# Hybrid decoder step on eight cores: key weights in two groups of heads, two tables transferred later, and the softmax stage on four strips in two halves of the heads

## The chip, the cores and the metric

The kernel runs on all 8 NeuronCores of one Trainium2 chip, one program per core. Each core has a TensorE (matmuls, written PE in the profile; PEld is its weight load), a VectorE (DVE), a ScalarE (ACT), a GpSimd (POOL), and SyncE (SP), which here issues the transfers. The cores 0 to 3 lie on one die, 4 to 7 on the other. The metric is the time on the device in microseconds of the slowest core, the median of several runs. Lower is better.

## The reference

One layer of a decoder that runs a retention branch and a multi-head latent attention (MLA) branch side by side, merges them by sigmoid gates, and ends in a squared-ReLU MLP. There is one prompt of 16 learned and 512 new tokens, and eight running sequences with one new token each and 4096 past tokens in a paged cache. The model width is 1024, retention has 4 heads (keys 128, values 256), MLA has 8 heads with a latent of 256, rotary parts of 32 and a page size of 128. Cut to what matters here:

```python
rq, rk, rv, rg, qa, ckv, kr, gr, gm = split_cols(rms_norm(h, norm_mix) @ w_in)
rq = rotary(rq, pos); rk = rotary(rk, pos) * RET_DK ** -0.5
q = rms_norm(rotary_part(rms_norm(qa, g_qa) @ w_qb), g_qn)
c = rms_norm(ckv, g_kva); kr = rotary(kr, pos)
# MLA, prompt:   k = rms_norm([c @ w_uk, kr], g_kn);  s = q . k * scale, masked to earlier tokens
#                p = softmax(s);  latent = p @ c;  o = latent @ w_uv
# MLA, new token: the same over 32 pages of the cache and the token itself
r = (silu(rg) * rms_norm(o_ret)) @ w_ret_o
m = o_mla @ w_mla_o
h = h + (sigmoid(gr) * r + sigmoid(gm) * m) @ w_out
u = relu(rms_norm(h, norm_ffn) @ w_up);  return h + (u * u) @ w_down
```

## The kernel before, in words

Each core computes 66 rows: 64 tokens of the prompt, and the new token of one sequence in two rows (OWN = 66). Keys and latents are needed for all 530 tokens (T), which lie in NT = 5 strips (TILES) of up to 128 tokens. Matrix products that matter for accuracy run in three terms: each operand is split into a high and a low part, and `tile` (L408) issues high x high, low x high and high x low for every block of 128 of the contraction (L416 to L418).

**The ring of weights.** All weights come as 68 tiles (STREAM, L81 to L92) of at most 128 x 2048 values, in the order kv, rk, qa, rq, qb, rv, rg, gr, gm, branch, out, MLP; G[name] is the first tile of a name: rk is 2, qa 4, rq 6, qb 8, rv 10, rg 14, branch 26, out 32, and the MLP begins at 36. SP issues the fetches in this order (`Ring.fetch`, L162), each behind a wait for the tile that last used its slot. There are four slots, and from tile 30 on (`late`) three more, which lie where the pages were and are free when the page latents are done. ScalarE makes the high part (`split_hi`, L172, written S(g) in the code) and VectorE the low part (`split_lo`, L177, L(g)), and TensorE counts `used` up when a tile is done. Every engine executes its instructions in the order in which they are written.

**The start.** SP issues the first four tiles, the inputs x_t and x_tok, the page table, then krot, the rest of consts, uk and decay (L1570 to L1586), and then the ring. TensorE multiplies by kv (L424 to L434) and then by the key weights rk: for each of the two tiles it goes through the four heads, so that the first head is complete when the second tile is half begun (L436 to L453). ScalarE evicts a head's two halves (`keys_out`), GpSimd and VectorE rotate them with krot (`rotate`, L1146). uk is first read by L490, decay by L1210. Four engines wait for all three of krot, uk and decay together: TensorE at L482, ScalarE at L959, GpSimd at L1500, VectorE at L1145, ahead of `norms` and `rotate`.

**The pages.** The list WORK has the first eight tiles of the gates (`gate`, tiles 14 to 21) and, between them, the 32 pages of the cache: each is turned, split, and multiplied by the key weights. ScalarE starts with `page_hi(0)` and S(16) (L1000, L1001).

**The softmax stage.** The list SOFT sets the order: for each strip t the scores of all heads for the core's own tokens (`prompt_scores`, L663), the last of the page work ("rope"), the gates 8 to 11 (tiles 22 to 25) and the maximum of the new token. A strip's scores take two banks, one for each half f of the heads; two strips share the four banks, and strip t waits until VectorE has taken strip t-2 out (L668). VectorE multiplies them by the keys' norms into `scores` (L1330), GpSimd adds the mask (L1561). After the list, in this order: the latents of the pages for the new token (`new_latent`, L700, 33 products, which are two matmul instructions each; output 8 x 256 in one bank) in three parts; between them the transposes of the prompt's maxima (L710), made by one reduction over the strips (L1362), the transposes of the retention output (L717), and the spreading of the maxima (L722). VectorE subtracts them (L1371), ScalarE takes one exponential over everything (L1032), VectorE sums (L1382); TensorE forms the prompt's latents (L732) and the sums over partitions (L737), and VectorE takes the reciprocal (L1386) and multiplies (L1391). Then come the output products: `ret_out` and `mla_out` (tiles 26 to 31), whose first is at L755, `out` (32 to 35) and the MLP.

## Time and profile before

| | us |
|---|---|
| three runs, median (lowest to highest) | 414.31 (412.81 to 414.46) |
| the profiled execution | 416.51 |
| its span on the slowest core (core 3) | 414.7 |
| spans of the eight cores | 405.3 to 414.7 |
| PE busy | 386.1 (93%) |
| DVE busy | 300.9 (73%) |
| ACT busy | 227.1 (55%) |
| POOL busy | 48.4 (12%) |
| weight and data transfers | 84.43 MB, mean 204 GB/s |

The profile page has the busy time of each engine; the span in slices; the queues of the transfers; the chain of waits, which goes back from the last instruction to what released it; the costliest groups of instructions; and the issues of the transfers. The profiled execution is one run and is 1.8 us longer than its span. A busy PE is not a PE at its peak, since matmuls are pipelined. In a row of instructions, "[14.65 <-DMA x]" says that the engine stood idle for 14.65 us before it and that the transfer x ended this.

### The profile page before, as it was taken

How to read it: one execution, taken by the hardware profiler on the slowest of the kernel's cores; microseconds unless marked ns; L12 is line 12 of the kernel's file. 1: busy time of each engine (PE TensorE's matmuls, PEld its weight loads, DVE VectorE, ACT ScalarE, POOL GpSimd, SP SyncE). 2: the span in 40 equal slices, each digit the busy share in tenths (PEclk: the TensorE clock that was granted, in tenths of full speed). 3: DMA queues.
4: the chain of work that ended last, by engine and by line, in shares of the span. 5: the costliest groups of instructions: out<-in, count | busy, mean ns of one | idle time of the engine just before them, and what ended most of it. 6: DMA issues, size and time to landing. Idle time of an engine off the chain costs nothing.

```text
span 414.7 us, 5564 instructions; the slowest of 8 cores (405.3 to 414.7 us)
## 1 busy us (share of the span) xinstructions
PE 386.1 (93%) x2136; PEld 279.1 (67%) x2136; DVE 300.9 (73%) x401; ACT 227.1 (55%) x326; POOL 48.4 (12%) x60
## 2 busy tenths in 40 slices
PE   0899978997999899999999998999988999999996
PEld 0899964486899688878885544566544665666563
DVE  3640999989454867787777867657979988887873
ACT  2666457463345676656662362206557676676670
POOL 0001271460050600000001420000000000000000
PEclk9989999889998999999999999999899888898988
DMA  7999456293068893622220541266998999999920
GB/s 178 338 305 303 158 166 169 85 259 112 2 161 286 304 298 99 224 100 104 103 104 1 202 135 69 83 222 215 322 324 282 307 329 330 341 346 341 328 84 26
DMA packets 13965, 84.43 MB, mean 204 GB/s; under 512 B 2012, under 2 KB 2158, under 8 KB 5746
## 3 DMA queue, kind: packets, MB, share of 16 engines
q1 hardware_dynamic: 12786, 79.35, 58.3%
q0 software_dynamic: 1152, 4.72, 3.7%
q8 instruction: 17, 0.28, 0.3%
q14 instruction: 10, 0.08, 0.1%
HBM read 83.10 MB, written 0.95 MB: 203 GB/s over the span
## 4 chain that ended last, share of the span: by engine, by line
PE 70%; DVE 13%; DMA 9%; SPq 3%; issue 2%; ACT 2%; POOL 0%; ACTq 0%; DVEq 0%
PE pair L416 13%; PE pair L418 12%; PE pair L417 12%; DMA decay<-in_decay 7%; PE pair L403 4%; PE pair L405 3%; PE pair L404 3%; DVE ring_lo L177 3%; PE pair L700 3%; PE pair L732 2%; PE pair L490 2%; PE pair L671 2%; DMA ring_raw<-in_w_rg 2%; PE pair L605 1%; ACT ring_hi L172 1%
## 5 line engine op out<-in xcount | busy, mean ns | idle before, releaser
L177 DVE TENSOR_TENSOR ring_lo<-ring_raw,ring_hi 128x2048 fp32r<-128x2048 f32 (+2 forms) x68 | 152.9, 2252 | 47.8 <-ACT ring_hi L172 45.8
L172 ACT ACTIVATE ring_hi<-ring_raw 128x2048 fp32r<-128x2048 f32 (+2 forms) x68 | 126.3, 1858 | 66.7 <-PE pair L418 52.6
L403 PE MATMUL pair<-wq_hi,page_t_hi 128*128 128x260 f32 x128 | 38.1, 298 | 0.0
L405 PE MATMUL pair<-wq_lo,page_t_hi 128*128 128x260 f32 x128 | 36.2, 283 | 0.0
L404 PE MATMUL pair<-wq_hi,page_t_lo 128*128 128x260 f32 x128 | 36.2, 283 | 0.0
L1011 ACT ACTIVATE k_squares<-pair 128x512 f32<-128x512 f32 x32 | 19.1, 598 | 27.9 <-PE pair L405 21.4
L416 PE MATMUL pair<-ring_hi,own_x_hi 128*66 128x512 f32 (+1 forms) x64 | 25.8, 403 | 4.4 <-DVE ring_lo L177 4.4
L1313 DVE TENSOR_REDUCE page_ssq<-k_squares 128x8 f32<-128x512 f32 x32 | 21.8, 683 | 10.5 <-ACT k_squares L1011 10.5
L416 PE MATMUL pair<-ring_hi,h_t_hi 128*66 128x512 f32 x64 | 26.6, 415 | 2.1 <-DVE h_t_lo L1444 2.1
L416 PE MATMUL pair<-ring_hi,u_t_hi 128*66 128x512 f32 x64 | 27.1, 424 | 0.0
L417 PE MATMUL pair<-ring_hi,u_t_lo 128*66 128x512 f32 x64 | 27.1, 424 | 0.0
L418 PE MATMUL pair<-ring_lo,u_t_hi 128*66 128x512 f32 x64 | 27.1, 423 | 0.0
L418 PE MATMUL pair<-ring_lo,h_t_hi 128*66 128x512 f32 x64 | 26.2, 410 | 0.0
L417 PE MATMUL pair<-ring_hi,h_t_lo 128*66 128x512 f32 x64 | 26.2, 409 | 0.0
L417 PE MATMUL pair<-ring_hi,own_x_lo 128*66 128x512 f32 (+1 forms) x64 | 24.9, 389 | 0.0
L418 PE MATMUL pair<-ring_lo,own_x_hi 128*66 128x512 f32 (+1 forms) x64 | 24.8, 388 | 0.0
L403 PEld LDWEIGHTS pair<-wq_hi,page_t_hi 128*128 128x128 f32 x128 | 24.1, 189 | 0.7
L404 PEld LDWEIGHTS pair<-wq_hi,page_t_lo 128*128 128x128 f32 x128 | 24.2, 189 | 0.3
L405 PEld LDWEIGHTS pair<-wq_lo,page_t_hi 128*128 128x128 f32 x128 | 24.1, 188 | 0.0
L430 PE MATMUL pair<-ring_hi,x_hi 128*128 128x288 f32 (+1 forms) x40 | 13.1, 328 | 11.5 <-DVE x_lo L1108 11.5
L448 PE MATMUL pair<-x_lo,ring_hi 128*128 128x266 f32 (+1 forms) x64 | 18.6, 290 | 0.0
L447 PE MATMUL pair<-x_hi,ring_hi 128*128 128x266 f32 (+1 forms) x64 | 18.5, 290 | 0.0
(315 smaller groups left out, 824.8 us busy)
## 6 DMA issues: line engine op xcount, KB each, us to landing
ring_raw<-in_w_up SPq DMA_DIRECT2D x16, 1024.0 KB, 7.1
ring_raw<-in_w_down SPq DMA_DIRECT2D x16, 1024.0 KB, 7.7
ring_raw<-in_w_rv SPq DMA_DIRECT2D x4, 1024.0 KB, 6.9
ring_raw<-in_w_rg SPq DMA_DIRECT2D x4, 1024.0 KB, 7.4
ring_raw<-in_w_gr SPq DMA_DIRECT2D x4, 1024.0 KB, 6.4
ring_raw<-in_w_gm SPq DMA_DIRECT2D x4, 1024.0 KB, 5.0
ring_raw<-in_w_ro SPq DMA_DIRECT2D x4, 1024.0 KB, 5.0
ring_raw<-in_w_out SPq DMA_DIRECT2D x4, 1024.0 KB, 4.8
```

What stands on the lines that cost most here:

```text
L172: self.nc.scalar.activation(self.high[g % self.HI][:, 0:k * c], self.raw[self.slot[g]][:, 0:k * c], ACT.Copy).then_inc(self.hi_done, 1)
L177: self.nc.vector.tensor_tensor(self.low[self.slot[g]][:, 0:k * c], self.raw[self.slot[g]][:, 0:k * c], self.high[g % self.HI][:, 0:k * c]. ...
L403: mm(out, xh, wh, start=(n == 0), stop=False, skip_group_check=True)
L404: mm(out, xl, wh, start=False, stop=False, skip_group_check=True)
L405: last = mm(out, xh, wl, start=False, stop=(n == len(pairs_of) - 1), skip_group_check=True)
L416: mm(out, xh(k), wh[:, k, :], start=(first and k == 0), stop=False, skip_group_check=True)
L417: mm(out, xl(k), wh[:, k, :], start=False, stop=False, skip_group_check=True)
L418: end = mm(out, xh(k), wl[:, k, :], start=False, stop=(last and k == nk - 1), skip_group_check=True)
L447: mm(out, ring.hi(g)[:, k, heads], xh, start=(i == 0 and k == 0), stop=False, skip_group_check=True)
L448: mm(out, ring.hi(g)[:, k, heads], xl, start=False, stop=False, skip_group_check=True)
L1011: nc.scalar.activation(k2[n % 2][:].rearrange("p (f h) d -> p f (h d)", f=2), pairs[n % 2][:, :, 0:HH * ND], ACT.Square).then_inc(k_sq, 1)
L1313: V.tensor_reduce(ssq[:, n, :], k2[n % 2][:], AX.X, ALU.add).then_inc(k_red, 1)
```

## The change

1. **Key weights.** The loop over the two rk tiles goes over heads 0 and 1 with both tiles first, and then over heads 2 and 3.
2. **Tables.** krot is counted with consts (`const_in`, now 32). uk and decay are issued after tile 5 of the ring (the second qa tile), and only their readers wait for them (`tables_in`, now 32). VectorE and GpSimd no longer wait for them ahead of `norms` and the rotation.
3. **The mask** is added on TensorE: a product of an identity with the mask, in the same accumulation as the scores. ScalarE makes copies of both in the matmul's type ahead of S(16). GpSimd's additions are gone.
4. **Maxima of the prompt** are taken strip by strip (from the second strip on) instead of in one reduction.
5. **Page latents on four strips of partitions.** Page n writes to the partitions from 32 (n mod 4) on; the four sums are added by the table `fold` in the product that turned them before. All 33 pages are in one run.
6. **Order of the stage.** All strips come first, then gate 8, maxima, page latents, spread, gate 9, the first half of the heads, gate 10, the second half, gate 11. Subtraction, exponential, sums, reciprocal and latents go by halves of the heads. The low splits of tiles 25 to 28 move behind the first sum, the second reciprocal and the new token's latent. ScalarE makes the parts of the MLA output before S(29) instead of after it.

```diff
-    SOFT = [("scores", 0), ("rope", NGR - 1), ("scores", 1), ("gate", 8), ("scores", 2), ("gate", 9), ("new_max", 0), ("scores", 3), ("gate", 10),
-            ("scores", 4), ("new_spread", 0), ("gate", 11)]
+    SOFT = [("scores", 0), ("rope", NGR - 1), ("scores", 1), ("scores", 2), ("scores", 3), ("new_max", 0), ("scores", 4), ("new_spread", 0),
+            ("gate", 8), ("max", 0), ("latent", 0), ("max_spread", 0), ("gate", 9), ("prompt_latent", 0), ("gate", 10), ("prompt_latent", 1), ("gate", 11)]
...
-        for i in range(2):
+        for n in range(4):
+            pair, i = divmod(n, 2)
             g = G["rk"] + i
             pe.wait_ge(ring.lo_done, g + 1)
-            for h in range(RH):
+            for h in range(RH // 2 * pair, RH // 2 * (pair + 1)):
...
+                mm(to.rearrange("p (h i) -> p h i", h=HH), ident_r[0:n, 0:n], mask_r[0:n, t, :].unsqueeze(1).to_broadcast([n, HH, OWN]), start=False, stop=False)
                 mm(to, kr_t[:, t0:t0 + n], qr_t[:, HH * f:HH * f + HH, :].rearrange("p h i -> p (h i)"), start=False, stop=True).then_inc(s_done, 1)
...
+                strip = P // GP * (n % GP)
+                done = mm(bank(7)[strip:strip + MH, 0:KVL], p_all[:, n, :], values, start=(n < GP), stop=(n > NPG - GP), skip_group_check=True)
...
+        def prompt_latent(f):
+            pe.wait_ge(p_exp, f + 1)
+            for r in range(2):
+                for t, (t0, n) in enumerate(TILES):
+                    last = mm(bank(2 * f + r)[:, 0:HH * OWN], c_tok[0:n, t, r * P:(r + 1) * P], scores[0:n, t, f, :], start=(t == 0), stop=(t == NT - 1))
+                last.then_inc(lat_done, 1)
+                if r == 1 - f:
+                    pe.wait_ge(l_summed, f + 1)
+                    pe.wait_ge(acc_out, 1)
+                    wait(pe, l_inv, f)
+                    mm(bank(7)[:, 0:HH * OWN], ones, l_part[:, f, :], start=True, stop=True).then_inc(l_done, 1)
+            if f == 1:
+                for r in range(2):
+                    mm(bank(6)[:, r * MH:(r + 1) * MH], acc[:, r * P:(r + 1) * P], const("fold"), start=True, stop=True, skip_group_check=True)
...
         page_hi(0)
+        copy(ident_r[:], ident)
+        copy(mask_r[:].rearrange("p t i -> p (t i)"), const("mask"))
         S(G["rv"] + RH + 2)
...
+            elif what == "max_spread":
+                act.wait_ge(turned, TURNED["ret"])
+                for f in range(2):
+                    copy(xr_hi[:, 4 * f:4 * f + 4, :].rearrange("p k i -> p (k i)"), bank(f)[:, 0:4 * OWN]).then_inc(part_hi, 1)
+                for f in range(2):
+                    act.wait_ge(p_sub, f + 1)
+                    exp(scores[:, :, f, :], scores[:, :, f, :]).then_inc(p_exp, 1)
+            elif what == "latent":
+                act.wait_ge(acc_step, 1)
+                copy(acc[:], bank(7)[:, 0:KVL]).then_inc(acc_out, 1)
...
-        dve.wait_ge(tables_in, 48)
         def rotate(h):
...
+            if t > 0:
+                dve.wait_ge(k_done, NPG)
+                dve.wait_ge(s_scaled, 2 * t + 2)
+                wait(dve, mx_step, t - 1)
+                so_far = scores[:, 0] if t == 1 else mx[:].rearrange("p (f n) -> p f n", f=2)
+                V.tensor_tensor(mx[:].rearrange("p (f n) -> p f n", f=2), so_far, scores[:, t], ALU.max).then_inc(mx_step if t < NT - 1 else pmax, 1)
+
+        def l_sum(f):
+            V.tensor_reduce(l_part[:, f, :], scores[:, :, f, :].rearrange("p t n -> p n t"), AX.X, ALU.add).then_inc(l_summed, 1)
+
+        def latents(f):
+            dve.wait_ge(l_done, f + 1)
+            V.reciprocal(inv_l[:, f, :], bank(7)[:, 0:HH * OWN]).then_inc(l_inv, 1)
+            if f == 1:
+                L(G["rg"] + 12)
...
             elif what == "gate":
                 gate(n)
-                L(G["rg"] + n + 3)
...
+                if n == 0:
+                    dve.wait_ge(d_exp, 1)
+                    V.tensor_reduce(l_new[:], p_all[:].rearrange("p g h -> p h g"), AX.X, ALU.add).then_inc(l_new_done, 1)
+                    dve.wait_ge(p_exp, 1)
+                    dve.wait_ge(p_sub, 2)
+                    l_sum(0)
+                    L(G["rg"] + 11)
+                else:
+                    dve.wait_ge(p_exp, 2)
+                    l_sum(1)
+                latents(n)
...
+        L(G["rg"] + 13, G["rg"] + 14)
...
-        sp.dma_start(krot[:], inputs["krot"]).then_inc(tables_in, 16)
+        sp.dma_start(krot[:], inputs["krot"]).then_inc(const_in, 16)
         sp.dma_start(consts[:, KD:NCONST], inputs["consts"][:, KD:NCONST]).then_inc(const_in, 16)
-        sp.dma_start(uk[:], inputs["uk"]).then_inc(tables_in, 16)
-        sp.dma_start(decay[:], inputs["decay"]).then_inc(tables_in, 16)
...
             ring.fetch(sp, g)
+            if g == 5:
+                sp.dma_start(uk[:], inputs["uk"]).then_inc(tables_in, 16)
+                sp.dma_start(decay[:], inputs["decay"]).then_inc(tables_in, 16)
```

## Rows read from the trace of the kernel before

**Rows 1.** Spans of the cores, with each core's mean granted clock.
```profile
core 3: 414.7 us, clock 0.945
...
core 5: 412.0 us, clock 0.963
```

**Rows 2.** Busy time by stretch, core 3.
```profile
core 3: us, PE busy (x) PEld busy (x) DVE busy (x) ACT busy (x) POOL busy (x), PEclk, DMA share, GB/s
217.68:277.01 59.33, 58.17 (x252) 31.42 (x250) 43.36 (x52) 19.14 (x18) 8.79 (x10) 1.00 0.36 124
277.01:325.00 47.99, 44.92 (x207) 27.29 (x207) 38.29 (x37) 28.95 (x25) 0.00 (x0) 0.94 0.82 272
325.00:395.00 70.00, 70.00 (x299) 42.00 (x297) 58.18 (x37) 48.96 (x37) 0.00 (x0) 0.88 0.99 333
```

**Rows 3.** DVE in order of time, core 3: start us, us, instruction, idle before.
```profile
41.75 0.17 DVE L1119 TENSOR_SCALAR x_and_c_tmp<-x_and_c_squares 128x5 f32<-128x5 f32 x1 [14.65 <-DMA decay<-in_decay]
...
66.03 0.14 DVE L1167 TENSOR_SCALAR qa_tmp<-qa_squares 66x1 f32<-66x1 f32 x1
```

**Rows 4.** The same instructions of DVE on core 2.
```profile
38.25 0.17 DVE L1119 TENSOR_SCALAR x_and_c_tmp<-x_and_c_squares 128x5 f32<-128x5 f32 x1 [12.41 <-ACT square_junk L835]
...
64.66 0.15 DVE L1167 TENSOR_SCALAR qa_tmp<-qa_squares 66x1 f32<-66x1 f32 x1
```

**Rows 5.** ACT in order of time, core 3.
```profile
60.31 1.91 ACT L172 ACTIVATE ring_hi<-ring_raw 128x2048 fp32r<-128x2048 f32 x1 [2.59 <-DMA ring_raw<-in_w_rq]
...
65.49 0.18 ACT L899 ACTIVATION_READ_ACCUMULATOR square_junk<-qa_tok 66x1 f32 x1
...
90.91 0.48 ACT L815 ACTIVATE ret_weights_hi<-ret_weights 128x328 fp32r<-128x328 f32 x1 [1.57 <-DVE ret_weights L1210]
...
138.59 1.92 ACT L172 ACTIVATE ring_hi<-ring_raw 128x2048 fp32r<-128x2048 f32 x1
```

**Rows 6.** PE in order of time, core 3: two neighbouring matmuls of a page.
```profile
213.39 0.28 PE L403 MATMUL pair<-wq_hi,page_t_hi 128*128 128x260 f32 x1
213.51 0.28 PE L404 MATMUL pair<-wq_hi,page_t_lo 128*128 128x260 f32 x1
```

**Rows 7.** Chain of waits, softmax stage, core 3: start us, us, what.
```profile
227.70 0.89 PE pair L671 x4
228.59 0.64 PE pair L672 x2
229.23 1.09 PE pair L671 x4
...
252.20 3.55 PE pair L700 x16
...
257.33 7.43 PE pair L700 x34
```

**Rows 8.** PE in order of time, core 3: the transposes of the maxima.
```profile
251.16 1.04 PE L710 MATMUL pair<-consts,max_part_prompt 128*66 128x128 f32 x8 [1.16 <-DVE max_part_prompt L1362]
```

**Rows 9.** Groups of instructions by form, 240 to 280 us: busy us, mean ns | idle before.
```profile
L1382 DVE TENSOR_REDUCE l_part_prompt<-scores_t 128x264 f32<-128x1320 f32 x2 | 4.7, 2406 | 1.2 <-ACT scores_t L1020 1.2
L1362 DVE TENSOR_REDUCE max_part_prompt<-scores_t 128x528 f32<-128x2640 f32 x1 | 4.7, 4709 | 0.8 <-POOL scores_t L1561 0.8
```

**Rows 10.** DVE in order of time, core 3: strip 1 out of its banks.
```profile
230.66 0.76 DVE L1330 TENSOR_TENSOR scores_t<-pair,k_rms 128x264 f32<-128x264 f32 x2
```

**Rows 11.** SP, core 3: issue of tiles 29 and 30, first start and time over both.
```profile
246.48 18.65 SPq L166 DMA_DIRECT2D ring_raw<-in_w_ro  x2
```

**Rows 12.** Transfers of weight tiles from 280 us on, core 3.
```profile
DMA to landing us min/median/max: 4.7/7.5/8.7
```

**Rows 13.** ACT in order of time, core 3: splits of tiles 29 and 67.
```profile
280.12 1.91 ACT L172 ACTIVATE ring_hi<-ring_raw 128x2048 fp32r<-128x2048 f32 x1 [14.94 <-PE pair L418]
...
402.13 1.91 ACT L172 ACTIVATE ring_hi<-ring_raw 128x2048 fp32r<-128x2048 f32 x1 [1.23 <-PE pair L418]
```

**Rows 14.** ACT in order of time, core 5: splits of tiles 29 and 67.
```profile
283.40 1.91 ACT L172 ACTIVATE ring_hi<-ring_raw 128x2048 fp32r<-128x2048 f32 x1 [14.94 <-PE pair L418]
...
400.34 1.92 ACT L172 ACTIVATE ring_hi<-ring_raw 128x2048 fp32r<-128x2048 f32 x1 [0.74 <-PE pair L418]
```

More of the change, by code:

```diff
@@ L456, in tensor @@
         pe.wait_ge(own_set, 2)
-        pe.wait_ge(const_in, 16)
+        pe.wait_ge(const_in, 32)
         pe.wait_ge(k_sin_done, 4)
@@ L685, in tensor @@
                 turn(bank(6)[0:MH, 2 * P:3 * P], mx_d[:], ident).then_inc(d_turned, 1)
-            else:
+            elif what == "new_spread":
                 pe.wait_ge(d_head, 2)
                 mm(bank(6)[:, 3 * P:3 * P + MH], ones[0:MH, :], mdiag_d[0:MH, :], start=True, stop=True).then_inc(d_spread, 1)
-        def new_latent(first, last):
-            for n in range(first, last):
-                if n == NPG:
-                    values = c_tok[:, 0, 0:KVL]
-                else:
-                    if n % GP == 0:
-                        pe.wait_ge(cv_in[n // GP], 16)
-                    values = page_values(n)
-                done = mm(bank(7)[0:MH, 0:KVL], p_all[:, n, :], values, start=(n == 0), stop=(n == NPG), skip_group_check=True)
-            return done
@@ new lines, in tensor @@
+            elif what == "max":
+                pe.wait_ge(pmax, 1)
+                for f in range(2):
+                    for h in range(HH):
+                        last = turn(bank(2 + f)[0:OWN, h * P:(h + 1) * P], mx[:, (HH * f + h) * OWN:(HH * f + h + 1) * OWN], ident)
+                    last.then_inc(pmax_turned, 1)
+            elif what == "max_spread":
+                for f in range(2):
+                    pe.wait_ge(pdiag, f + 1)
+                    mm(bank(2 + f)[:, 0:HH * OWN], ones[0:OWN, :], mdiag[:, HH * f:HH * f + HH, :].rearrange("p h i -> p (h i)"), start=True, stop=True).then_inc(pspread, 1)
+                pe.wait_ge(ret_ready, RH)
+                pe.wait_ge(s_scaled, 2 * NT)
+                for k in range(KD):
+                    last = turn(bank(k // 4)[:, (k % 4) * OWN:(k % 4 + 1) * OWN],
+                                o_tok[:, k // 2, (k % 2) * P:(k % 2 + 1) * P], ident[0:OWN, 0:OWN])
+                last.then_inc(turned, 1)
+            elif what == "latent":
+                pe.wait_ge(d_exp, 1)
+                pe.wait_ge(sn_ready, RH)
+                new_latent(0, NPG + 1).then_inc(acc_step, 1)
+            else:
+                if n == 0:
+                    pe.wait_ge(part_lo, PARTS["xr"] + 2)
+                prompt_latent(n)
@@ L1027, in scalar @@
                 exp(p_all[:], s_all[:]).then_inc(d_exp, 1)
-        act.wait_ge(turned, TURNED["ret"])
-        for f in range(2):
-            copy(xr_hi[:, 4 * f:4 * f + 4, :].rearrange("p k i -> p (k i)"), bank(f)[:, 0:4 * OWN]).then_inc(part_hi, 1)
-        act.wait_ge(p_sub, 2)
-        exp(scores[:].rearrange("p t f n -> p (t f n)"), scores[:].rearrange("p t f n -> p (t f n)")).then_inc(p_exp, 1)
-        act.wait_ge(acc_step, 1)
-        copy(acc[:], bank(7)[0:MH, 0:KVL]).then_inc(acc_out, 1)
-        act.wait_ge(ring.used, G["branch"] + 1)
-        S(G["branch"] + 3)
+            elif what == "max_spread":
+                act.wait_ge(turned, TURNED["ret"])
+                for f in range(2):
+                    copy(xr_hi[:, 4 * f:4 * f + 4, :].rearrange("p k i -> p (k i)"), bank(f)[:, 0:4 * OWN]).then_inc(part_hi, 1)
+                for f in range(2):
+                    act.wait_ge(p_sub, f + 1)
+                    exp(scores[:, :, f, :], scores[:, :, f, :]).then_inc(p_exp, 1)
+            elif what == "latent":
+                act.wait_ge(acc_step, 1)
+                copy(acc[:], bank(7)[:, 0:KVL]).then_inc(acc_out, 1)
         act.wait_ge(ov_done, 1)
@@ L1042, in scalar @@
                 copy(o_hi[half, 2 * f:2 * f + 2, :], heads_of(6 + f).rearrange("p (h o) i -> p h o i", o=2)[half, :, odd, :]).then_inc(part_hi, 1)
+        act.wait_ge(ring.used, G["branch"] + 1)
+        S(G["branch"] + 3)
         def mix_high(f):
@@ L1331, in prompt_scores @@
                                 wide(kn_y[0:n, t, HH * f:HH * f + HH], OWN), ALU.mult).then_inc(s_scaled, 1)
+            if t > 0:
[11 more added lines that the diff above has]
+                L(G["rg"] + 12)
+            dve.wait_ge(l_inv, f + 1)
+            for r in range(2):
+                dve.wait_ge(lat_done, 2 * f + r + 1)
+                V.tensor_tensor(lat_t[:, r, HH * f:HH * f + HH, :].rearrange("p h i -> p (h i)"), bank(2 * f + r)[:, 0:HH * OWN], inv_l[:, f, :], ALU.mult).then_inc(lat_out, 1)
         for what, n in SOFT:
@@ L1662, in _tables @@
     put("ones", np.ones((P, P), f))
+    put("fold", np.arange(P)[:, None] % (P // GP) == np.arange(MH))
     ang = (pos.astype(f)[:, None] * _inverse(RD // 2)[None, :]).astype(np.float64)
```

123 lines of the change are left out of this document (42 added, 81 removed).

## The prediction

> **What bounds the kernel now.** I read the spans of the cores first, then busy time by stretch, then the chain of waits, then each engine's instructions around the changed lines, last the weight transfers. Core 3 sets the time with 414.7 us; core 5 ended at 412.0 [rows 1]. In the softmax stage, from the first score strip at 217.68 to the first retention output matmul at 277.01, TensorE is busy 58.17 of 59.33 us while DVE is busy 43.36: what is worth something there is TensorE work, and not DVE work that it covers. The DMA engines are only 0.36 busy there, but 0.82 in the next 48 us and 0.99, at 333 GB/s, from 325 to 395 [rows 2]. So the last third has two bounds close together, TensorE and the weight stream. The first 100 us is another thing: DVE stands idle for 14.65 us until the decay table has landed [rows 3].
>
> **Part 1, tables and key weights.** DVE, GpSimd, ScalarE and TensorE no longer wait for uk and decay at the start. DVE's norms began at 41.75 on core 3, released by decay [rows 3]. Core 2 shows the same kernel without that wait: there the norms began at 38.25, released by ScalarE's squares, 3.5 us earlier [rows 4]. But is that carried? DVE's next fixed point, the squares of the query latent, came at 66.03 on core 3 and 64.66 on core 2 [rows 3, 4], and what holds ScalarE ahead of it is the second rq tile: its split waited on the transfer until 60.31, and the qa squares were read at 65.49 [rows 5]. That transfer needs the slot of the second rk tile, and both orders of the key matmuls release that slot at the same last matmul. So DVE could start 66.03 - 65.7 = 0.4 us earlier at most, and then waits for ScalarE instead. The new key order brings heads 0 and 1 out earlier, and heads 2 and 3 at the same count of matmuls; it frees the first rk slot after three quarters instead of half of them, so the first rq tile is fetched about 6 us later, still ahead of its use. uk and decay now stand on SP behind the two qa tiles and ahead of rq; they land 20 us before their first reader. I count -0.4 us; bounds 0 and -3.5.
>
> ScalarE gets two copies (128x128 and 128x330) between page_hi(0) and the split at 138.59, which follows without a gap. A 128x328 copy takes 0.48 [rows 5]; both, overlapped, about 0.6, with bounds 0 (if the tile lands late anyway) and 1.0. DVE's low split, the state update and TensorE's page turns are queued behind that split, so I put it on the path: +0.6.
>
> **Part 2, TensorE in the softmax stage.** Four edits change its work.
> - The mask becomes ten matmuls of single pass type over 264 columns. The nearest ones, 260 columns, start 0.12 apart [rows 6]: 10 x 0.12 = +1.2. GpSimd's adds go; they were beside TensorE.
> - The page latents are 66 matmul instructions of 256 columns on one strip of 8 output rows, in three runs; two of them are 16 in 3.55 us and 34 in 7.43, 0.22 each [rows 7], so 66 x 0.22 = 14.6 us. Now page n writes partitions 32(n mod 4) on. No row of before has two matmuls on different column strips, so the price lies between 14.6 (no overlap) and 14.6/4 = 3.7. I take the middle for a reason in the code: each page is two instructions to the same strip, which must follow each other, and only the second of one page and the first of the next can run side by side. That makes one instruction time per page, 33 x 0.22 = 7.3: -7.3. The change adds no wait inside the run.
> - The stall of 1.16 us before the maxima's transposes goes [rows 8]: it was the one reduction of 4.71 us over all strips [rows 9]; the running maxima are done between the strips, and gate 8 stands between the last strip and the transposes: -1.2.
> - With the gates moved behind the strips, a strip is 0.89 + 0.64 + 1.09 + 0.64 = 3.26 [rows 7], with its mask 3.5; TensorE comes to strip 3 at about 217.7 + 3 x 3.5 + 0.4 (rope) = 228.6. It needs strip 1 out of its bank, and DVE does that only behind the pages' norm chain, from 230.66 on [rows 10]. Without GpSimd on the shared data DVE may be 0.4 earlier. I count a new wait of +2.0; queued behind it are strip 3, the new token's maximum and everything after; bounds 1 and 3.
>
> Sum: 1.2 - 7.3 - 1.2 + 2.0 = -5.3. Reordered work adds nothing to it: I walked DVE and ScalarE through the new order with their durations of before. The two halves (subtract, exponential, sum, reciprocal) each fit beside a gate or a latent product, and DVE waits some 6 us while the page latents run. The tightest place is the second half's sum, 2.41 us [rows 9], which stands behind the reciprocal and the products of the first half: it ends 0.5 us before TensorE asks for it. The low splits that move behind these sums come 2 us or more before their tiles. If that cover is thinner by 1 us, TensorE waits that 0.5. TensorE's own account for core 3 is then 414.7 - 0.4 + 0.6 - 5.3 = 409.6.
>
> The Trainium skill, TensorE: Matmul & The Clock Gate (Part 3: Packing small matmuls), gives a measured 2.38 times for three column tiles of 512 columns; by that the latents would take 14.6/2.38 = 6.1 us, an estimate, 1.2 less than my term. No row here shows it either way.
>
> **Part 3, the weight stream, which the moved gates hold up.** A slot of the ring is free when its tile is used, and SP issues in order. Tile 29 (the fourth of the branch) needs gate 11's slot. Before, gate 11 was done early: SP issued 29 at 246.48 and tile 30 at 264.8, when the page latents released the extra slots [rows 11]. Now gate 11 is the last thing in the stage, just ahead of the output at 277.01 - 5.1 = 271.9. So 29 goes out at 271.9, and 30 to 67 behind it: the stream starts 7 us later and has a tile more. It makes up for this by having had slack, 0.36 and 0.82 busy [rows 2]; from here it never rests. A tile is 1.049 MB: at 333 GB/s 3.15 us [rows 2], and a first one lands 4.7 us after its issue [rows 12].
> Core 3: 271.9 + 4.7 + 38 x 3.15 = 396.3 for the last tile; its split stood at 402.13 [rows 13], so at 397.0 by TensorE's account: TensorE still decides, 409.6.
> Core 5: it was 3.3 us behind core 3 at this place (283.40 against 280.12 for the split of tile 29), yet its last split stood at 400.34, ahead of core 3's [rows 13, 14]. Its stream: 275.2 + 4.7 + 119.7 = 399.6, and from that split to its end 412.0 - 400.34 = 11.7: 411.3. So the unthrottled cores become bound by the stream and one of them sets the time. Gain 414.7 - 411.3 = 3.4, of the 5.1 on TensorE.
>
> The profiled execution took 416.51 us with 1.8 around the span; the median of the three runs is 414.31, so I take the change in span off that: 410.9 us.
>
> **Rivals.**
> A. The strips do not overlap (or plain fp32 matmuls take the whole array). For it: nothing in the trace shows overlap, each page has two passes. Against it: outputs and weights (8 columns) are disjoint. Then the latents stay at 14.6, everything behind them 7.3 later: TensorE 416.9 on core 3, tile 29 at 282.5 on core 5, end 418.6. Slower by 3.9: 418.2 us. It decides from the point where the overlap saves less than 3 us.
> B. All four strips run together, 3.7 us: another 3.6 off, stream included, 407.7 in span, 407.3 us. This is what the first table of the Trainium skill, TensorEngine Tiling (Array Packing), Theoretical Speedup, allows for at most 32 output columns ("Up to 4x"). Against it: the pairs of instructions on one strip.
> C. The overlap is there, but the late stream eats it. With all cores reading without a pause from 272 on, at 324 GB/s (3% less than the 333 of rows 2) a tile takes 3.24 us and core 5 ends 3.4 later: 414.3 us, no change. For it: no row has a stream without a pause over 120 us, only a mean over 70. Against it: that mean was taken while the eight cores ran this same stage.
> D. The start carries its whole 3.5 us: 407.8. Against it: cores 2 and 3, which differ by just this and lose it again [rows 3, 4].
>
> **How the numbers follow.** Forecast 0.42 (own range 408.8 to 412.8), A 0.28, B 0.13, C 0.12, D 0.05. A measurement of this kernel tells about 0.5%, 2.1 us, from no change: faster is below 412.2, slower above 416.4. Faster: four fifths of the forecast, 0.33, with B and D: 0.51; same: the rest of it, 0.09, with C: 0.21; slower: A, 0.28. The range 407 to 418.6 reaches from just under B and D to A.
>
> **What would show it.** Right: the 66 page instructions spanning about 7.3 us, not 14.6 or 3.7; a TensorE wait near 2 us before the fourth strip, released by DVE; no wait ahead of the maxima; SP issuing tile 29 directly after gate 11 near 272 and ScalarE's splits in the last 60 us waiting on transfers on the cores with the higher clock; DVE's norms at 38.3 but the qa squares still near 65.6. Wrong: ScalarE never waiting on a weight tile after 290 (then the TensorE account holds and 409.2 us or less comes out), or a new DVE wait between the two halves.

## The result and the profile after

The changed kernel is slower: 420.12 us median (417.84 to 422.56, 4 runs) against 414.38 (412.81 to 415.26, 4 runs) of the kernel before in the same comparison, a ratio of 1.0174 with a 95% interval of 1.0119 to 1.0229. The forecast was 410.9 us and its range ended at 418.6, so both missed. The profiled execution, the slowest of the four, took 422.56 us; core 5 sets its time with a span of 420.8, the others take 406.7 to 414.5.

Two parts of the page first: the granted clock and the load of the DMA engines in 40 slices of 10.5 us each, then the chain that ended last, and the weight transfers with their median us to landing.

```profile
PEclk9999997998699699999999758999989999999999
DMA  7999273292039982523330003228999999999970
...
PE 28%; DMA 10%; DVE 5%; ACT 1%; issue 0%; ACTq 0%
...
ring_raw<-in_w_up SPq DMA_DIRECT2D x16, 1024.0 KB, 12.2
ring_raw<-in_w_down SPq DMA_DIRECT2D x16, 1024.0 KB, 12.6
```

Two things stand out. The clock digits drop to 7 and 5 in slices 23 and 24 (231 to 252 us), inside the softmax stage, where the kernel before had a granted clock of 1.00 [rows 2]. And the DMA digits are 0 in slices 22 to 24, then low, and 9 from slice 29 (295 us) almost to the end: a stream that starts late and then never rests. The transfers in the chain (DMA 10%) are now those of the last weights; before they were 9%, of which the decay table took 7. A tile lands 12 us after its issue, since issues queue behind each other; it was 4.7 to 8.7 [rows 12].

Busy time by stretch of core 5, cut where the wait and the half-speed stretch end:

```profile
core 5: us, PE busy (x) PEld busy (x) DVE busy (x) ACT busy (x) POOL busy (x), PEclk, DMA share, GB/s
218.00:236.31 18.31, 16.65 (x92) 12.44 (x90) 14.91 (x32) 6.19 (x12) 0.00 (x0) 0.99 0.16 59
236.31:256.94 20.63, 20.63 (x51) 9.79 (x52) 6.59 (x15) 1.42 (x2) 0.00 (x0) 0.51 0.04 5
283.00:325.00 42.00, 35.93 (x165) 21.00 (x163) 31.76 (x28) 23.72 (x19) 0.00 (x0) 0.96 0.93 305
325.00:400.00 75.00, 72.97 (x332) 42.70 (x331) 64.01 (x42) 54.27 (x41) 0.00 (x0) 1.00 1.00 336
```

TensorE in the same core, in order of time:

```profile
232.73 1.16 PE L674 MATMUL pair<-q_absorbed,c_t 128*128 128x264 f32 x4
...
236.31 2.13 PE L674 MATMUL pair<-q_absorbed,c_t 128*128 128x264 f32 x4 [1.66 <-DVE scores_t L1341]
...
256.94 1.48 PE L687 MATMUL pair<-page_group_x,p_pages 128*8 128x256 f32 x24
258.24 2.34 PE L687 MATMUL pair<-page_group_y,p_pages 128*8 128x256 f32 x40
260.40 0.59 PE L687 MATMUL pair<-c_tok,p_pages 128*8 128x256 f32 x2
260.92 1.16 PE L734 MATMUL pair<-max_diag_prompt,consts 66*128 66x264 f32 x4
...
283.00 0.39 PE L418 MATMUL pair<-ring_hi,ret_t_hi 128*66 128x512 f32 x1
```

The four matmuls that took 1.16 us take 2.13 from 236.31 on, right behind the one wait that the stage has. In the 20.63 us up to the page latents TensorE is busy without a gap, and its granted clock is 0.51: the 1.2 GHz level. On six of the eight cores the half speed begins with strip 3 at once; on cores 0 and 4 it begins within 2 us. The page latents (before: 14.6 us, from [rows 7]) take 256.94 to 260.92, 4.0 us.

ScalarE's splits of tiles 29 and 67 on core 5, which answer to [rows 14], and SP's issue of tile 29:

```profile
283.19 0.80 SPq L166 DMA_DIRECT2D ring_raw<-in_w_ro  x2
...
289.58 1.92 ACT L172 ACTIVATE ring_hi<-ring_raw 128x2048 fp32r<-128x2048 f32 x1 [0.64 <-issue]
293.24 1.91 ACT L172 ACTIVATE ring_hi<-ring_raw 128x2048 fp32r<-128x2048 f32 x1 [1.75 <-DMA ring_raw<-in_w_ro]
...
409.33 1.92 ACT L172 ACTIVATE ring_hi<-ring_raw 128x2048 fp32r<-128x2048 f32 x1 [0.29 <-DMA ring_raw<-in_w_down]
```

Tile 29 is issued when gate 11 is done, at 283.19, the next splits wait for transfers, and the last one still does. From split to split it is 119.75 us for 38 tiles: 3.15 each.

The table sets these marks side by side: the start of the first score strip, the first retention output matmul, and the end of the span, each read from the trace of that core. The two differences are the stage and the last third.

```
kernel                         core  strip 0   output    end    stage  last third
before                           3    217.68   277.01   414.7   59.3   137.7
before                           5    220.95   280.28   412.0   59.3   131.7
changed                          0    216.09   272.76   408.6   56.7   135.8
changed                          5    223.36   283.00   420.8   59.6   137.8
strip 1 ahead of norm chain      5    217.53   266.60   402.2   49.1   135.6
strip 1 ahead of norm chain      4    220.23   269.28   407.0   49.1   137.7
strips alone (from before)       0    219.06   279.62   410.2   60.6   130.6
gates ahead                      4    220.12   280.90   411.2   60.8   130.3
gates between                    5    218.83   267.44   398.1   48.6   130.7
gates between                    1    221.62   270.23   401.5   48.6   131.3
```

### The profile page after: what moved, and what is told of

It reads as the page before. It is cut to its first block and busy times, and to the rows that moved or that the text cites. A ratio compares the mean times of both kernels' runs of the same rounds, so it can differ in the third digit from the quotient of the medians.

```text
span 420.8 us, 5586 instructions; the slowest of 8 cores (406.7 to 420.8 us)
## 1 busy us (share of the span) xinstructions
PE 385.7 (92%) x2146; PEld 279.1 (66%) x2146; DVE 297.9 (71%) x405; ACT 226.5 (54%) x328; POOL 36.7 (9%) x50
## 5 line engine op out<-in xcount | busy, mean ns | idle before, releaser
L177 DVE TENSOR_TENSOR ring_lo<-ring_raw,ring_hi 128x2048 fp32r<-128x2048 f32 (+2 forms) x68 | 151.0, 2226 | 48.1 <-ACT ring_hi L172 47.8
L418 PE MATMUL pair<-ring_hi,own_x_hi 128*66 128x512 f32 (+1 forms) x64 | 28.9, 451 | 3.2 <-DVE ring_lo L177 3.2
L418 PE MATMUL pair<-ring_hi,h_t_hi 128*66 128x512 f32 x64 | 25.6, 401 | 2.8 <-DVE h_t_lo L1468 2.1
L419 PE MATMUL pair<-ring_hi,own_x_lo 128*66 128x512 f32 (+1 forms) x64 | 27.8, 434 | 0.0
L420 PE MATMUL pair<-ring_lo,own_x_hi 128*66 128x512 f32 (+1 forms) x64 | 27.5, 430 | 0.0
L418 PE MATMUL pair<-ring_hi,u_t_hi 128*66 128x512 f32 x64 | 25.4, 397 | 0.5 <-DVE ring_lo L177 0.5
L419 PE MATMUL pair<-ring_hi,u_t_lo 128*66 128x512 f32 x64 | 25.2, 393 | 0.0
L420 PE MATMUL pair<-ring_lo,u_t_hi 128*66 128x512 f32 x64 | 25.1, 393 | 0.0
L419 PE MATMUL pair<-ring_hi,h_t_lo 128*66 128x512 f32 x64 | 25.1, 393 | 0.0
L539 PE MATMUL pair<-ret_weights_hi,x_tok_hi 128*128 128x328 f32 (+1 forms) x40 | 16.3, 407 | 2.4 <-DVE mixed_x_lo L1243 2.3
```

Source lines behind the costliest of these rows:

```text
L177: self.nc.vector.tensor_tensor(self.low[self.slot[g]][:, 0:k * c], self.raw[self.slot[g]][:, 0:k * c], self.high[g % self.HI][:, 0:k * c]. ...
L418: mm(out, xh(k), wh[:, k, :], start=(first and k == 0), stop=False, skip_group_check=True)
L419: mm(out, xl(k), wh[:, k, :], start=False, stop=False, skip_group_check=True)
L420: end = mm(out, xh(k), wl[:, k, :], start=False, stop=(last and k == nk - 1), skip_group_check=True)
L539: mm(out, xh, a_hi[0:n, t, :], start=(t == 0), stop=False, skip_group_check=True)
```

## The experiments

The theory was that two costs come one on top of the other: (1) the wait ahead of strip 3 drops TensorE to its lower level for some 20 us, and (2) gate 11, now last in the stage, passes every delay on to a weight stream that has no slack. The rivals were that only one of the two counts, or that the clock falls for another reason.

**Take the wait away, and nothing else (e1_strip1_first).** DVE scales strip 1 before the pages' norm chain and not after it:

```diff
-        for what, n in SOFT:
+        for what, n in [SOFT[0], SOFT[2], SOFT[1]] + SOFT[3:]:   # DVE alone
```

> The changed kernel with one thing in another order: DVE scales score strip 1 ahead of the pages' norm chain, not behind it. Theory 1 (the wait): the 1.66 us wait ahead of strip 3 is what puts TensorE at its lower clock (1.2 GHz) for the next 20 us (core 5: 236.3 to 256.8). With the wait gone the granted clock stays at 1.00 from 218 to 257 and the stage, first strip to first retention output matmul, takes 59.6 - 1.7 - 10.2 = 48 us. Tile 29 goes out 10 to 12 us earlier and the end follows it: out + 136.5, 408 to 411 us. Theory 2 (the clock falls here for another reason, the late gates or the eight cores' load): the wait goes, the stage still takes 56 us or more, and the time stays at 418 or above. Theory 3 (the late weight stream alone sets the end and the clock costs nothing): time within 1.5 us of 420.

Measured: 410.51 us, ratio 0.993 (0.9898 to 0.9962). Core 5, TensorE in order of time (strips 2 and 3, then the page latents), and by stretch:

```profile
226.90 1.16 PE L674 MATMUL pair<-q_absorbed,c_t 128*128 128x264 f32 x4
...
228.75 1.16 PE L674 MATMUL pair<-q_absorbed,c_t 128*128 128x264 f32 x4
...
240.54 1.48 PE L687 MATMUL pair<-page_group_x,p_pages 128*8 128x256 f32 x24
```

```profile
core 5: us, PE busy (x) PEld busy (x) DVE busy (x) ACT busy (x) POOL busy (x), PEclk, DMA share, GB/s
217.53:237.53 20.00, 19.91 (x81) 11.30 (x80) 15.84 (x35) 3.91 (x5) 0.00 (x0) 1.00 0.00 1
237.53:266.60 29.07, 29.03 (x183) 18.24 (x182) 22.16 (x24) 11.64 (x11) 0.00 (x0) 1.00 0.32 109
```

No wait, clock 1.00, and the stage takes 49.1 us on all eight cores, against 56.7 to 59.6 in the changed kernel. On core 5 that is 59.64 - 49.07 = 10.6 us, of which 1.7 is the wait itself and 8.9 the half-speed stretch behind it: from strip 3 to the page latents it is 20.63 us there and 240.54 - 228.75 = 11.79 here. The last third stays at 134 to 138 us: tile 29 still goes out only when the output begins, at 266.79. Three DVE instructions in another place moved the kernel from 1.7% slower to 0.7% faster. In the same comparison the changed kernel with only two copies moved (e3, below), which keeps the wait, stands at 1.0109, so the wait and what it brings cost 1.8 to 2.4%.

**Late stream without the cure for the wait (e6_gates_ahead).** Gates 9, 10 and 11 ahead of the prompt latents:

```diff
-... ("max_spread", 0), ("gate", 9), ("prompt_latent", 0), ("gate", 10), ("prompt_latent", 1), ("gate", 11)]
+... ("max_spread", 0), ("gate", 9), ("gate", 10), ("gate", 11), ("prompt_latent", 0), ("prompt_latent", 1)]
```

> The changed kernel with gates 9, 10 and 11 all ahead of the two prompt latents (the low splits of the fourth gate tile and the first output tile moved with them); the wait of 1.66 us ahead of strip 3 is left in. It prices the late stream alone. Theory 1 (clock and stream are two costs): the stretch at the lower clock stays on most cores and the stage keeps its 57 to 60 us; tile 29 goes out some 11 us ahead of the first output matmul, so TensorE is the bound of the last third again and the end is out + 132 instead of out + 136.5: 414 to 416.5 us, so 4 to 5 us under the changed kernel, the other 8 to 10 being the clock's. Theory 2 (the clock's fall is the whole miss): no gain over 418 to 420. Theory 3 (the late gates are the whole miss): 409 to 411.

Measured: 413.86 us, ratio 1.0068 (1.0028 to 1.0108). Core 4, TensorE at gate 10, SP's issue of tiles 29 and 30, and the last third:

```profile
261.80 0.49 PE L418 MATMUL pair<-ring_hi,own_x_hi 128*66 128x512 f32 x1 [2.70 <-ACT sig_mla L1005]
262.10 0.63 PE L419 MATMUL pair<-ring_hi,own_x_lo 128*66 128x512 f32 x1
...
269.16 0.80 SPq L166 DMA_DIRECT2D ring_raw<-in_w_ro  x2
```

```profile
core 4: us, PE busy (x) PEld busy (x) DVE busy (x) ACT busy (x) POOL busy (x), PEclk, DMA share, GB/s
325.00:395.00 70.00, 70.00 (x323) 41.93 (x322) 62.50 (x39) 51.99 (x39) 0.00 (x0) 1.00 1.00 337
```

The last third falls to 130.3 us and TensorE is busy all of it. Tile 29 goes out at 269.16, 11.7 us ahead of the first output matmul. I had not seen one thing: gate 10 uses the bank that gate 9's sigmoid reads, and ScalarE runs that sigmoid behind the exponentials, so there is a new wait of 2.70 us. Behind it came half speed once more on this core (0.63 for what takes 0.39) and on three others; on the four remaining cores the clock stayed at 1.00. The stage is 60.8 us here and up to 62.4 on other cores; only on core 1, where the clock did not fall behind the wait of 1.66 us, is it 54.7. In the mean of the eight cores the stage is 2.1 us longer than in the changed kernel (60.8 against 58.7) and the last third 6.4 shorter (130.2 against 136.6). The kernel gains about 1% on the changed one (1.0068 against 1.0174), all of it in the last third. Against e3 (1.0109) the times alone would not tell; the marks in the profiles do. Both costs are there.

**Both cures (e4_gates_between).** Gates 8 and 9 stand between the strips again, gate 10 ahead of the maxima, gate 11 ahead of the prompt latents; DVE's low splits of tiles `rg`+11 and `rg`+12 come earlier and both sums stand ahead of the first reciprocal:

```diff
+    SOFT = [("scores", 0), ("rope", NGR - 1), ("scores", 1), ("gate", 8), ("scores", 2), ("gate", 9), ("new_max", 0), ("scores", 3), ("scores", 4),
+            ("new_spread", 0), ("gate", 10), ("max", 0), ("latent", 0), ("max_spread", 0), ("gate", 11), ("prompt_latent", 0), ("prompt_latent", 1)]
```

> The changed kernel with gates 8 and 9 again between the strips (after strips 1 and 2), gate 10 ahead of the maxima and gate 11 ahead of the prompt latents; DVE's low splits of the fourth gate tile and of the first output tile earlier, both sums ahead of the first reciprocal. Theory 1 (wait, then clock, then stream): no wait ahead of strip 3, clock 1.00 in the stage, 48 us of stage; tile 29 goes out about 11 us ahead of the first output matmul, so the stream is bound no longer by gate 11: its end is 11 us earlier relative to the output, and TensorE's account holds, out + 132 to 133: 404 to 406 us, that is 3 to 5 us below the kernel that only loses the wait. Theory 2 (the stream rate is the limit wherever it starts, or TensorE is the limit already): same time as the kernel that only loses the wait, within 1 us.

Measured: 403.25 us, ratio 0.9756 (0.969 to 0.9822), a little under the range expected.

```profile
core 5: us, PE busy (x) PEld busy (x) DVE busy (x) ACT busy (x) POOL busy (x), PEclk, DMA share, GB/s
218.83:267.44 48.61, 48.56 (x261) 29.45 (x260) 37.18 (x55) 18.04 (x18) 0.00 (x0) 1.00 0.39 132
...
325.00:395.00 70.00, 69.24 (x316) 40.85 (x314) 58.64 (x37) 46.16 (x34) 0.00 (x0) 1.00 0.86 298
```

The stage is 48.6 us on every core, and the stream moves 132 GB/s during it; afterwards it is 0.86 busy where the changed kernel had 1.00. Against the kernel that only loses the wait 1.7% is gained (0.9756 against 0.993), about 7 us, give or take 3 by the two intervals. In the mean of the eight cores the stage is 0.5 us shorter and the last third 5.2 (131.3 against 136.4). That is the price of the late gates; e6 shows nearly the same, 6.4 us, with the wait left in.

**The strips alone (e2_strips_alone).** The kernel before, with only the page latents on four strips:

```diff
-                done = mm(bank(7)[0:MH, 0:KVL], p_all[:, n, :], values, start=(n == 0), stop=(n == NPG), ...)
+                strip = P // GP * (n % GP)
+                done = mm(bank(7)[strip:strip + MH, 0:KVL], p_all[:, n, :], values, start=(n < GP), stop=(n > NPG - GP), ...)
```

> The kernel before with only the page latents on four strips of output partitions (folded by one matrix of ones and zeros); gates, masks, tables as before. Latents: 66 instructions in 4 to 4.5 us instead of 14.6 in all theories. Theory 1: the three runs no longer cover DVE and ScalarE: a wait near 1 us before the maxima are spread, and about 3.5 us before the prompt latents (subtract 3.0 and exponential 2.8 against a run of 2.0); behind these waits the clock falls to its lower level for up to 20 us, so that 10.1 - 4.5 of gain turns into a loss of 2 to 5: 412 to 419 us. Theory 2 (waits cost only their own length): 414.4 - 10.1 + 4.5 = 408.8 us. The stream is not the bound, gate 11 stands early: tile 30 goes out near 259 on core 3.

Measured: 412.76 us, ratio 0.9996 (0.9963 to 1.0029). Core 0, TensorE in order of time, and the stretch behind the second wait:

```profile
252.53 1.89 PE L711 MATMUL pair<-consts,max_part_prompt 128*66 128x128 f32 x8 [3.72 <-DVE max_part_prompt L1363]
...
257.66 1.91 PE L701 MATMUL pair<-page_group_y,p_pages 128*8 128x256 f32 x32
...
263.22 9.68 PE L733 MATMUL pair<-scores_t,c_tok 128*128 128x264 f32 x20 [3.24 <-ACT scores_t L1021]
```

```profile
core 0: us, PE busy (x) PEld busy (x) DVE busy (x) ACT busy (x) POOL busy (x), PEclk, DMA share, GB/s
263.22:277.00 13.78, 13.78 (x40) 9.17 (x40) 8.10 (x4) 0.22 (x1) 0.00 (x0) 0.67 0.64 219
```

The latents had been the cover for DVE and ScalarE. With the first run down to 1.05 us, the wait for the maxima's reduction grows from 1.16 [rows 8] to 3.72, which I had put at a later place, and the exponentials add 3.24. The prompt latents behind them take 9.68 us, where the next twenty, at the full clock, take 5.28: 10 us of matmuls saved, 60.6 us of stage (57.6 to 60.7 on the eight cores, 59.3 before). So the change needs its new order of work; the strips alone are worth nothing.

**What makes the strips overlap (e7_blocked_strips, e8_two_strips).** Both start from the kernel with gates between. In the first, eight neighbouring pages share a strip; in the second the pages alternate between two strips only (shortened: the flags `start` and `stop` follow, and e8 folds two strips).

```diff
-                strip = P // GP * (n % GP)
+                strip = P // GP * min(n // (NPG // GP), GP - 1)     # e7
+                strip = P // GP * (n % 2)                           # e8
```

> The kernel with the gates between the strips; pages 0 to 7 write the first strip of output partitions, 8 to 15 the second and so on, so that neighbouring matmuls are on the same strip. Theory 1 (overlap is between neighbours on different strips, in the order of issue): the 66 page instructions take 0.22 us each again, 14 us or more, and TensorE's stage is 10 us longer. Theory 2 (an instruction on 8 output columns is cheap wherever it stands, or each strip has its own queue): about 4 us, as with the pages dealt out in turn.

> The kernel with the gates between the strips, pages dealt out to two strips only. Theory 1 (the time goes as the number of strips in turn, two instructions on one strip following at its own pace): 14.6 / 2 = 7.3 us for the 66 instructions. Theory 2 (the prediction's reason: only the second instruction of a page runs beside the first of the next, whatever the number of strips): the same as with four strips, 4 us. Theory 3 (no gain with two): 14.6.

Measured: 412.82 and 403.34 us, one run each. The page instructions of e7, then of e8, core 5:

```profile
248.85 4.49 PE L688 MATMUL pair<-page_group_x,p_pages 128*8 128x256 f32 x24
253.19 7.09 PE L688 MATMUL pair<-page_group_y,p_pages 128*8 128x256 f32 x40
```

```profile
241.43 2.76 PE L687 MATMUL pair<-page_group_x,p_pages 128*8 128x256 f32 x24
244.02 4.49 PE L687 MATMUL pair<-page_group_y,p_pages 128*8 128x256 f32 x40
```

All 66 instructions: 11.8 us in blocks, 7.5 dealt out to two strips, 4.0 to four. The stage shows the same differences, on all eight cores: 56.4 us in blocks, 52.2 with two strips, 48.6 with four; the single times of the kernels tell less. The overlap is between neighbours in the order of issue, and it goes as the number of strips that take turns; the two instructions of one page do not hold it back. In blocks an instruction takes 0.18 us, not the 0.22 of [rows 7]; why stays open.

**The two copies (e3_copies_later, e5_gates_and_copies, e11_gates_and_copies_again).** ScalarE's two copies behind page 16 of the page loop, in the changed kernel and in the one with gates between.

```diff
-        copy(ident_r[:], ident)
-        copy(mask_r[:].rearrange("p t i -> p (t i)"), const("mask"))
+                if n == 16:  # in the page loop, behind page_hi
+                    copy(ident_r[:], ident)
+                    copy(mask_r[:].rearrange("p t i -> p (t i)"), const("mask"))
```

> The changed kernel with ScalarE's two copies (identity and mask) behind page 16 of the page loop instead of ahead of the split of tile 16. Theory 1: the wait of TensorE for the state update near 135 to 140 shrinks by 0.5 to 0.6 us on every core (from 1.65 to 1.1 on core 4, from 1.82 to under 1.3 on core 2), and fewer cores have a stretch at the lower clock behind it, worth up to 3 us on these: time 416 to 419. Theory 2: the copies are covered, the waits stay as they are, 420 us.

> The kernel with the gates between the strips, and ScalarE's two copies behind page 16. Theory 1 (the copies stand on the path to the state update): TensorE's wait near 137 shrinks by 0.5 us and fewer cores are at the lower clock behind it: 402 to 403 us, against 403.25 of the kernel with the gates between alone. Theory 2 (covered): same within 0.5 us.

> The kernel with gates between the strips and copies later once more, as the reference for the two other kernels of this comparison: 401.9 us as in its first run.

Measured: 418.47 (ratio 1.0109, 1.0038 to 1.0181) against the changed kernel's 1.0174 (1.0119 to 1.0229); and with gates between 401.86 and 403.51 (0.9719, 0.9671 to 0.9766; 0.9782, 0.9726 to 0.9838) against 0.9756. None of these differences is clear of noise. TensorE's wait for the state update was 0.90 to 2.41 us on the cores of the changed kernel and 0.84 to 2.49 with the copies later, 1.76 in the mean of both. Inconclusive for the time; the step of 0.5 us is not to be seen at that wait.

But one core of that run shows what the clock costs. The same wait of 1.66 us, core 5:

```profile
231.71 1.16 PE L674 MATMUL pair<-q_absorbed,c_t 128*128 128x264 f32 x4 [1.66 <-DVE scores_t L1342]
```

```profile
core 5: us, PE busy (x) PEld busy (x) DVE busy (x) ACT busy (x) POOL busy (x), PEclk, DMA share, GB/s
218.00:257.00 39.00, 37.30 (x214) 22.17 (x212) 28.03 (x48) 13.71 (x17) 0.00 (x0) 1.00 0.15 55
```

Here the clock did not fall, and the stage took 218.76 to 269.32, 50.6 us: the 49.1 of the kernel without the wait plus its length. The other 15 cores of the two profiles took 56.7 to 59.7. Core 1 of e6 is the second such case. No core of e1 or of the kernels with gates between, which have no such wait, shows a fall in the stage. So the wait is what the fall needs, but it doesn't bring it every time: 22 of the 24 cores in the three profiles with this wait paid. With eight cores the slowest counts, and in each of these profiles several cores paid the full price.

**Mask back on GpSimd, start as before (e9_mask_gpsimd, e10_start_as_before).** Both from the kernel with gates between and copies later.

```diff
# e9: DVE's maximum waits for GpSimd's add
-                mm(to..., ident_r[0:n, 0:n], mask_r[0:n, t, :]..., start=False, stop=False)
+                G_.tensor_tensor(part, part, const("mask", n)[...]..., ALU.add).then_inc(s_masked, 1)
# e10: keys tile by tile, uk and decay ahead of the weight stream, waited for at the norms
-        for n in range(4):
-            pair, i = divmod(n, 2)
+        for i in range(2):
```

> The kernel with gates between the strips and copies later, but the mask added by GpSimd again instead of by ten matmuls; the running maximum of a strip then waits for GpSimd. Theory 1 (mask matmuls cost TensorE 0.21 us each, as the strips of the changed kernel show: 3.68 us a strip against 3.26): the stage is 2.1 us shorter, 46.5 us, and the time 2 us lower, 399.5 to 400.5. Theory 2 (GpSimd's adds slow DVE on the shared data and delay the maxima, so that a wait comes back ahead of the transposes or the norm chain): stage 48.6 or longer, time 402 or, if the clock falls behind that wait, 408.

> The kernel with gates between the strips and copies later, but the start as before: key matmuls tile by tile, both tables fetched ahead of the weight stream and waited for. Theory 1 (the prediction's: the 3.5 us on DVE are swallowed by ScalarE's wait for the second rq tile): DVE's norms at 41.8 instead of 38.5, squares of the query latent within 0.5 us of 65.6, time 402 to 403, up to 0.5 above the same kernel with the new start. Theory 2 (the new start carries): 3 us slower, 405.

Measured: 402.36 (0.979, 0.9715 to 0.9865) and 402.16 (0.9743, 0.9691 to 0.9796); the reference of that comparison is the 403.51 above. With the mask on GpSimd the stage takes 47.5 us, 1.1 less than 48.6, half of what I expected, and the time does not show it. Strip 3 and the start of the short last strip, core 5, with the mask on TensorE (gates between) and then on GpSimd:

```profile
235.72 1.05 PE L674 MATMUL pair<-q_absorbed,c_t 128*128 128x264 f32 x4
...
239.31 1.06 PE L674 MATMUL pair<-q_absorbed,c_t 128*18 128x264 f32 x4
```

```profile
236.51 1.05 PE L674 MATMUL pair<-q_absorbed,c_t 128*128 128x264 f32 x4
...
239.86 1.07 PE L674 MATMUL pair<-q_absorbed,c_t 128*18 128x264 f32 x4
```

From start to start strip 3 takes 3.59 us with its two mask matmuls and 3.35 without, 0.12 for each; the short strip takes 3.53 and 3.08. That makes 4 x 0.24 + 0.45 = 1.4 us for all ten, and not 2.1. My 2.1 set 3.68, from start to start, against the 3.26 of the chain in [rows 7], where the first step is counted only from the end of the work ahead of it (227.70; the matmul starts at 227.54).

The old start gives the same time as the new one. In the mean of the eight cores the norms begin at 40.6, released by the decay table, against 39.0 in e11, and the squares of the query latent are read at 65.0 against 64.8. Only on core 3, where the table lands last (44.45), do the squares come later too, at 68.12 against 63.89. The prediction's reading of the start holds in the mean, not on that core.

## Why the prediction was wrong, step by step

- **The new wait ahead of strip 3, +2.0 (bounds 1 and 3): this step failed.** The wait came where it was put, released by DVE, and took 1.66 us. But I priced it at its length and treated the matmuls behind it as before. They ran at the lower level for 20.6 us, 8.9 us more. On core 5 its price is 10.6 us, and my upper bound was 3; e1, where the wait is gone, has the clock at 1.00 and the stage at 49.1. The Trainium skill, TensorE: Matmul & The Clock Gate, HAM oscillation — how this bites in real kernels, says that waits between groups of matmuls can throttle the array, so that the next group starts at half rate; the trace agrees, 0.51 granted behind the wait. Here one wait of 1.66 us was enough on 22 of 24 cores. The trace of before had a wait of 1.16 us in the stage at 1.00, and I took this as leave to ignore the clock.
- **Page latents, -7.3: right sign, mis-sized.** They fell from 14.6 to 4.0 us, -10.6, a factor of 3.7. The reason given, that the pair of instructions on one strip must follow each other and halves the gain, is refuted: two strips give 7.5 and four give 4.0. This was rival B's price. Its page, TensorEngine Tiling (Array Packing), Theoretical Speedup, in the Trainium skill allows up to four times; the trace agrees with 3.7. Rival A, the one slower case that I had, is out: the kernel did become slower, but by another mechanism.
- **Mask, +1.2: nearly right.** By e9 the ten matmuls take 1.4 us, 0.12 each on full strips, as [rows 6] had it. What was too short is the strip itself: 3.26 is the chain's figure, from start to start it is 3.35 before and 3.6 to 3.7 with the mask, so TensorE came to strip 3 later than the forecast had it and the wait was 1.66 and not 2.0.
- **No stall ahead of the maxima, -1.2: right.** There is none in the stage but the one at strip 3. The halves fit too: e1 keeps the new order and has no wait in the stage.
- **Start, -0.4: right in the mean, wrong on core 3.** DVE on core 3:

```profile
38.51 0.17 DVE L1131 TENSOR_SCALAR x_and_c_tmp<-x_and_c_squares 128x5 f32<-128x5 f32 x1 [11.70 <-ACT square_junk L842]
...
63.24 0.15 DVE L1178 TENSOR_SCALAR qa_tmp<-qa_squares 66x1 f32<-66x1 f32 x1
```

  The norms begin at 38.51, where 38.3 was forecast. The squares were to stay near 65.6, held by ScalarE and the second rq tile; on core 3 they come at 63.24, 2.8 us earlier than in [rows 3]. In the mean of the eight cores they come at 64.4 against 65.2 before, and e10 shows no time in it.
- **Copies, +0.6: not settled.** e3 leaves the mean of TensorE's wait behind them at 1.76 us. Core 5 did reach the stage 2.4 us later than before (223.36 against 220.95), behind a wait of 2.41 us at 140.65 and a stretch at 0.50 up to 147. Such stretches are in the kernel before too, and their place differs from core to core; in the mean of the eight cores the stage begins 0.7 us earlier than before (217.1 against 217.8).
- **Weight stream: right, and it decided.** Tile 29 goes out directly behind gate 11; a tile takes 3.15 us, exactly the figure used, with no sign of rival C's 3.24; from the last split to the end it is 420.8 - 409.33 = 11.5, forecast 11.7. Only the first landing took 6.3 us and not the 4.7 used. For core 5 the account was 275.2 for the output; it came at 283.0. Of these 7.8 us, 2.2 had been lost ahead of the stage and 5.6 in it: the stage took 59.6 and not 54.0. The pieces above give 8.9 (clock) - 3.3 (latents) + 0.2 (mask) - 0.3 (the wait's own length) = 5.5 for it. The stream then carried all 7.8 to the end, and 1.7 more. Set against core 5 of the kernel before, the loss of 8.8 us is 2.4 ahead of the stage, 0.3 in it and 6.1 in the last third (137.8 against 131.7), of which the account of the stream had 4.4.
- **TensorE's account of the last third was too long.** I carried on core 3's 137.7 us, in which the granted clock was 0.88 to 0.94 [rows 2]. In the kernels where TensorE is the bound of the last third (e2, e4, e6) the clock there is 0.99 to 1.00, and it takes 129.5 to 132.1. This didn't move the forecast end, as the stream was later, but it moved the forecast gain: the 3.4 us are core 3's 414.7 at that lower clock less core 5's new end, while core 5 alone was to go from 412.0 to 411.3. That profile was no typical execution of the kernel before: its cores have a mean granted clock of 0.935 to 0.979, and in 38 of the 39 executions that the experiments were compared with no core is below 0.974.

So one piece was missing from the prediction, what a wait does to the matmuls behind it, and it is the larger part of the 9.1 us between the forecast of -3.4 and the measured +5.7. Without the wait and the fall (e1) the kernel stands at 0.993, or 411.5 us on the 414.38 of the kernel before. That this lies beside the forecast of 410.9 is in part luck: the latents gained 3.3 us more than forecast there, and the 2.0 of the wait are gone too.

## What to carry to other kernels

When a change adds a wait ahead of dense TensorE work, look at the granted clock behind it and price the matmuls there at half speed too, and first see whether the releasing engine can do that instruction earlier: here only its order was wrong. A faster block of TensorE work takes away cover, so find what it covered before counting the gain, and let the work that frees a ring's slots stand as early as its inputs allow (the late gates cost 5.2 to 6.4 us of the last third). With both put right (gates between, 403.25 us, ratio 0.9756) the change beats the kernel before.

## What the runs showed of the hardware that I had not expected

- A single wait of 1.66 us took TensorE to a granted clock of 0.51 for 20.6 us on core 5, while it was busy without a gap. On core 0 of the same profile the stretch was 14 us. Of the 24 cores in the three profiles with this wait (the changed kernel, e3, e6) 22 show the loss, and two do not (stages of 50.6 and 54.7 us). Behind the wait of 2.70 us in e6 four cores fell and four did not. Why some cores escape is not settled.
- Plain fp32 matmuls with 8 output rows overlap across strips of the output nearly in full: 66 of them in 4.0 us on four strips in turn, 7.5 on two, 11.8 in blocks on one strip after another.
- The weight stream holds its rate over 120 us without a pause: 3.15 us for 1.049 MB on core 5, as in the 70 us of [rows 2]. On all eight cores of the changed kernel it moved 332 to 338 GB/s from 325 to 395 us.
